# Stores and loads of x issued by SyncE in ScalarE's place, in a four-layer hybrid decoder

### What does this kernel compute?

```python
for l in range(4):
    h = rms_norm(x, pre_mix_g[l])
    u = h @ w_in[l]                                   # 1024 -> 2560
    u_conf, u_sc, u_att, u_lru = jnp.split(u, splits, axis=-1)
    y_a = conformer_conv_mixer(u_conf, ...)           # GLU, causal depthwise conv of 31 taps, group norm, swish
    y_b = short_conv_mixer(u_sc, sconv_w[l])          # B * conv3(C * x)
    y_c = moba_attention(u_att)                       # 4 heads, top-3 past blocks of 256 and the own block
    y_d = rglru_mixer(u_lru, ...)                     # conv4, RG-LRU, GeLU gate
    y = jnp.concatenate([y_a, y_b, y_c, y_d], axis=-1) @ w_out[l]
    x = x + rms_norm(y, post_mix_g[l])
    h = rms_norm(x, pre_mlp_g[l])
    m = jnp.square(jax.nn.relu(h @ mlp_w1[l])) @ mlp_w2[l]
    x = x + rms_norm(m, post_mlp_g[l])
```

### What was edited?

The two branches `xstore` and `xload` are moved from ScalarE's program to SyncE's, with the same waits and the same DMAs, at their places in the common order. The final waits for the last stores move with them. The first loads of x (tiles 0 to 2) stay where they were.

```diff
@@ sync_program
                 elif kind == "conv" and a[1:] == ("c", 0):
                     shifted(a[0], 1)
+                elif kind == "xstore":
+                    f, c = a
+                    b = f % 3
+                    to = out_d if f >= NI - 4 else xs_d
+                    sp.wait_ge(*v_x.at((f, 24, 2 * c + 1)))
+                    if f >= 3:
+                        sp.wait_ge(*d_xs[b].at(f - 3))
+                    e.dma_start(out=to[f % 4][:, 2 * c * T:(2 * c + 2) * T], in_=xb[b][:, 2 * c:2 * c + 2, :].rearrange("p c t -> p (c t)")).then_inc(*d_xs[b].up(f, 16))
+                elif kind == "xload":
+                    n = a[0] + 1
+                    f = n - 3
+                    b = n % 3
+                    if n < NI:
+                        sp.wait_ge(*d_xs[b].at(f))
+                        x_there(sp, f)
+                        if n >= 4:
+                            sp.wait_ge(*d_xs[(n - 4) % 3].at(n - 4))
+                        src = x_d if n < 4 else xs_d
+                        for c in range(4):
+                            e.dma_start(out=xb[b][:, 2 * c:2 * c + 2, :].rearrange("p c t -> p (c t)"), in_=src[n % 4][:, 2 * c * T:(2 * c + 2) * T]).then_inc(*d_xl[b].up(n, 16))
+            for f in range(NI - 3, NI):
+                sp.wait_ge(*d_xs[f % 3].at(f))
@@ scalar_program
-                elif kind == "xstore":
...
-                elif kind == "xload":
...
-            for f in range(NI - 3, NI):
-                act.wait_ge(*d_xs[f % 3].at(f))
```

### What does the profiler show before the change?

The page is one execution under the profiler, slowest core; times in us unless marked ns, Lnnn a source line. Parts: engine busy times, 40 slices in busy tenths (PEclk is TensorE's granted clock), DMA queues, the critical chain, the costliest instruction groups (busy, mean ns, idle before and its releaser), DMA issues.

```text
span 3185.5 us, 51034 instructions; the slowest of 8 cores (3169.5 to 3185.5 us)
## 1 busy us (share of the span) xinstructions
PE 3058.2 (96%) x15200; PEld 1398.0 (44%) x15200; DVE 1777.6 (56%) x3339; ACT 1487.9 (47%) x2547; POOL 781.7 (25%) x1484
## 2 busy tenths in 40 slices
PE   6699999999999999999999999999999999999987
PEld 2244444444444444444444444444444444444433
DVE  2565564645647365473655657456473655646462
ACT  3653454643445355463434546355453544546401
POOL 2022222122222222213222221222323222221221
PEclk9799999999999999999999999999999999999999
DMA  9399999899999999979999998998999999897886
GB/s 191 49 161 134 171 142 153 154 135 172 153 164 159 147 180 130 166 128 147 187 139 175 149 159 155 143 163 129 160 171 148 189 139 169 137 152 133 131 149 118
DMA packets 260822, 480.26 MB, mean 151 GB/s; under 512 B 34896, under 2 KB 56272, under 8 KB 260304
## 3 DMA queue, kind: packets, MB, share of 16 engines
q0 software_dynamic: 212544, 386.49, 82.5%
q10 hardware_dynamic: 17280, 66.07, 7.3%
q1 hardware_dynamic: 30736, 24.44, 3.1%
HBM read 812.02 MB, written 33.55 MB: 265 GB/s over the span
## 4 chain that ended last, share of the span: by engine, by line
PE 86%; DVE 5%; issue 3%; DMA 2%; ACT 2%; SPq 1%; DVEq 0%; ACTq 0%; POOL 0%; POOLq 0%
PE ps L476 32%; PE ps L664 28%; PE ps L653 7%; PE ps L478 5%; PE ps L577 3%; PE ps L595 3%; PE ps L605 2%; PE ps L515 2%; PE ps L621 1%; PE ps L638 1%; DVE sb_hid L1094 1%; DMA sb_R<-sb_gc 1%; DMA sb_wb<-w_in 1%; SPq L415 1%; DVE sb_sel L1027 1%
## 5 line engine op out<-in xcount | busy, mean ns | idle before, releaser
L459 POOL DMA_DIRECT2D sb_wb<-w x1024 | 540.3, 528 | 1730.1 <-PE ps L478 1238.6
L664 PE MATMUL ps<-sb_hid,sb_wb 128*128 128x512 bf16 x4096 | 906.4, 379 | 0.1
L476 PE MATMUL ps<-sb_hB,sb_wb 128*128 128x512 bf16 x3584 | 860.2, 380 | 14.9 <-DVE sb_hid L1096 14.0
L664 PEld LDWEIGHTS ps<-sb_hid,sb_wb 128*128 128x128 bf16 x4096 | 400.2, 98 | 477.4 <-issue 0.6
L476 PEld LDWEIGHTS ps<-sb_hB,sb_wb 128*128 128x128 bf16 x3584 | 342.4, 98 | 438.4 <-issue 62.8
L476 PE MATMUL ps<-sb_hA,sb_wb 128*128 128x512 bf16 x2016 | 485.3, 381 | 3.9 <-DMA sb_wb<-w_in 2.8
L1094 DVE TENSOR_SCALAR sb_hid<-ps 128x512 bf16<-128x512 f32 x512 | 352.4, 688 | 243.2 <-PE ps L478 240.4
L810 ACT ACTIVATE sb_pt<-ps 128x512 bf16<-128x512 f32 (+3 forms) x640 | 317.5, 531 | 314.1 <-PE ps L577 190.4
L914 ACT COPY sb_R<-ps 128x512 f32<-128x512 f32 x256 | 149.9, 585 | 571.2 <-PE ps L664 375.2
L1096 DVE TENSOR_TENSOR sb_hid<-sb_hid,ps 128x512 bf16<-128x512 bf16 x512 | 352.3, 688 | 54.3 <-DVE sb_hid L1094 1.4
L476 PEld LDWEIGHTS ps<-sb_hA,sb_wb 128*128 128x128 bf16 x2016 | 194.7, 98 | 242.5 <-issue 20.4
(11 more groups left out here) (119 smaller groups left out, 2657.1 us busy)
## 6 DMA issues: line engine op xcount, KB each, us to landing
sb_wb<-w POOLq DMA_DIRECT2D x1024, 256.0 KB, 5.8
sb_wb<-w_in POOLq DMA_DIRECT2D x320, 256.0 KB, 6.3
sb_wb<-w_out POOLq DMA_DIRECT2D x128, 256.0 KB, 5.9
xs<-sb_x ACTq DMA_DIRECT2D x48, 512.0 KB, 11.6
sb_x<-xs ACTq DMA_DIRECT2D x48, 512.0 KB, 11.2
sb_R<-sb_gc SPq DMA_DIRECT2D x512, 33.8 KB, 5.4
out<-sb_x ACTq DMA_DIRECT2D x16, 512.0 KB, 6.3
sb_qaug<-qconst SPq DMA_DIRECT2D x64, 64.0 KB, 4.5
```

Of the source, the lines that this page charges most:

```text
L459: e.dma_start(out=wb[slot][:], in_=w_d[l, j]).then_inc(*d_wb[slot].up(key, 16))
L476: e.matmul(psb[bank][:], lhsT=wt[:, kc, :], rhs=h[:, kc, :], start=(kc == 0), stop=False)
L664: q = e.matmul(psb[bank][:], lhsT=wt[:, k, :], rhs=hid[:, 8 * qt + k, :], start=(qt + k == 0), stop=(qt == 3 and k == 7))
```

### How fast was the old version?

| | before |
|---|---|
| time, median of 3 runs | 3179.52 us (3177.9 to 3181.73) |
| profiled execution: its own time / span of the slowest core | 3187.01 us / 3185.5 us |
| PE busy | 3058.2 us (96%) |
| DVE busy | 1777.6 us (56%) |
| ACT busy | 1487.9 us (47%) |
| POOL busy | 781.7 us (25%) |
| queue of GpSimd (weights), share of 16 DMA engines | 82.5%, 386.49 MB |
| queue of ScalarE (q10) | 7.3%, 66.07 MB |
| queue of SyncE (q1) | 3.1%, 24.44 MB |
| stores of x, issue to landing, median | 11.6 us (48 to `xs`), 6.3 us (16 to `out`) |
| loads of x from `xs`, issue to landing, median | 11.2 us |
| shifted copies, issue to landing, median | 5.4 us (512 of 33.8 KB) |

### What did the forecast say?

The prediction took TensorE to bound the kernel, with 86% of the chain that ended last. It summed 2 us (ScalarE's issues) and 1 us (copies) to 3 us less, 3176.5 us, with 3169 to 3185 us in 8 of 10 cases.

### Did it help?

Run time stayed within half a per cent, down by 0.46%.

| | before | after |
|---|---|---|
| time, median | 3181.53 us (first 3 runs: 3179.52) | 3169.31 us |
| ratio of after to before | | 0.9954, 95% interval 0.9933 to 0.9976 |
| profiled execution: its own time / span of the slowest core | 3187.01 / 3185.5 us | 3167.99 / 3166.4 us |
| spans of the 8 cores | 3169.5 to 3185.5 us | 3161.9 to 3166.4 us |
| PE / DVE / ACT busy, slowest core | 3058.2 / 1777.6 / 1487.9 us | 3052.4 / 1777.1 / 1487.2 us |

The kernel is 0.46% faster by the ratio (the two medians alone, 12.2 us apart, give 0.38%, inside the same interval), and its cores, which were 16 us apart, are now 4.5 us apart.

What follows compares the result with a forecast made beforehand.

Steps and rivals of the forecast that it cites:

- what TensorE's wait for the copies was worth: First shifted copies on SyncE: stores stand less among them; 1 us saved of TensorE's 7.4 us wait in 4 times.
- the second figure as a bound: ScalarE's issuing on the chain that ended last: rounds to 0%, so at most 16 us of 3185.5 us can come back.
- ScalarE freed: Stores and loads leave ScalarE: 2 us gained, a third of TensorE's 6.4 us wait for the scores' exponentials.
- The loads: On SyncE behind the second 16 copies: leave at about 1360, not 1368.31; next reader at 1393.08, so nothing waits.
- The way to slower: Second copies behind 2 MB of stores in one queue: convolution waits 0.7 us more per tile, 16 times, 3190 us; slower chance 0.16.

### Why was the prediction wrong?

The prediction expected 3 us, a time of 3176.5 us and most likely no change beyond 0.2%. Measured were 3169.31 us, 0.46% less than before, at the lower end of its range of 3169 to 3185 us.

**The main cause.** Before, ScalarE's four stores of 512 KB entered the DMA engines about 4 and 6 us after the first of SyncE's 16 shifted copies in tile 8, the first of its layer (such tiles are called tiles 0 here, the next ones tiles 1 to 3). There the copies landed after 8.9 us at the median and 13.3 us at most, and TensorE, which after the change has some 10 us between the issue of the last copy and the convolution that reads it, waited 3.68 us. After the change the stores leave after the sixteenth copy, the copies land after 4.7 us (5.5 at most), and no core has such a wait. All 38 waits of the eight cores ahead of this convolution had ended 0.24 to 0.41 us after the slowest of the 16 copies landed. It is bytes and place: with the stores where they were but a quarter of their size the kernel took 0.9958 of the time of before (0.9942 to 0.9975), the change 0.9954. With full stores issued by ScalarE itself in a gap at the end of the copies, the profiled execution took 3171.84 us, and the 13 tiles from tile 2 to the start of tile 15 took 2492.2 to 2493.8 us on the eight cores, against 2496.2 to 2508.6 before and 2491.4 to 2491.7 after the change.

**The step that failed: what TensorE's wait for the copies was worth.** The prediction named that wait and saw that the stores would stand less among the copies, but it took 1 us of the 7.4 us as saved. Measured was 17.1 us over 13 tiles on the core that set the time of the profiled execution (4.6 to 17.1 us over the eight cores, 12.2 us between the median times). Four errors stand in that term:

- It was read in the wrong tile. The sampled one was the fourth of its layer, where 17 us lie between the last copy's issue (1330.8) and the convolution (1347.89). Those tiles took 203.1 to 203.4 us before and 203.0 to 203.4 after. The wait was nearly all in tiles 0 and 1 (of the tiles 2 only tile 6 had one, 0.2 us there and 0.5 us on core 6), where the convolution comes some 10 us after the last copy. A tile 0 fell from up to 187.7 us to 181.4 us.
- The wait was larger than its row. Two more rows of the same convolution, 3.7 and 0.4 us, were put down to ScalarE; in tile 8 the 3.68 us end at 1547.29, where the slowest copy lands (1533.7 + 13.3). All three vanished together: 7.4 + 3.7 + 0.4 = 11.5 us.
- A long wait cost more than itself. During 3.7 us without a matmul TensorE's granted clock fell, stood at 0.50 (1.2 GHz) for the next 3.54 us and averaged 0.62 over 2.67 us more. The 3.68 us cost 6.34 us. The other wait of this length, 3.74 us in tile 4, was followed by 3.5 us at 0.51; the one of 2.12 us in tile 12 by 1.00, and it cost 2.2 us. The Trainium skill, page "TensorE: Matmul & The Clock Gate", Part 1, lists two states, 1.2 and 2.4 GHz; the rows of 0.50 and 1.00 agree.
- Nothing else of the copies was left to wait for, so all of it was saved, not a seventh.

The page before had shown where to look. Its chain that ended last had the copies themselves and SyncE's issuing of them with 1% of the span each, 33.3 and 31.8 us, while ScalarE's issuing rounded to 0%; the prediction used the second figure as a bound and left the first ones aside. After the change neither is among the lines of the chain.

**ScalarE freed: the mechanism is real, the term was not.** The prediction counted 2 us for the issues that leave ScalarE, a third of TensorE's wait for the scores' exponentials. With the loads alone moved the ratio was 0.9996 (0.9981 to 1.0011), and that wait was 6.4 us in 11 times before and after the whole change. Where it was in the way it did cost: with ScalarE's four stores put 2.01 us long at a busy place of its program (behind its copy of the second gate b), its issuing came onto the chain with 1%, tiles 1 to 3 were about a microsecond longer each than after the change, and the ratio was 0.9995 (0.9985 to 1.0005) although the wait for the copies had gone. In a place where ScalarE was idle the same stores left the time near that of the change.

**The loads: right.** They left about 8 us earlier after the start of the tile, and nothing waited for them in either kernel.

**The way to slower: a true mechanism whose condition was not met.** The prediction feared copies behind 2 MB of stores in one queue (its 16 times 0.7 us on 3179.5 us make 3190.7, where it wrote 3190). After the change, in tile 7, the second copies start 18.7 us after the first store (1317.94 to 1336.60), and no wait came. With SyncE's stores put behind the sixth and the eighth of the first copies, those of tile 8 landed after 12.4 us at the median (16.1 at most), a tile 0 took 190.0 to 193.8 us, and the kernel was 1.019 times as long as before. The Trainium skill, page "DMA: Bandwidth & Descriptors", section "Queues, rings and completion order", says that a DMA engine takes turns between the queues that have work for it and takes the descriptors of one queue in their order; copies hurt more by stores ahead of them in their own queue (12.4 us) than by stores in the other (8.9 us) agree with that. That this order is the reason was not shown by itself: the last of those copies was also issued some 2 us later.

**What moves the metric.** The time is that of the slowest core. Cores 3 and 0 had a span of 3169.5 and 3170.5 us before, not far from 3166 after; cores 6 and 7, with 12.0 and 11.5 us of waits ahead of this convolution against 3.6 and 4.1, had 3183.7 and 3185.5, and the longer sets the time. The change took away what spread them.

**Still open.** With the stores alone moved the kernel took 0.9966 of the time of before (0.9942 to 0.9989) and the whole change 0.9954 (0.9933 to 0.9976). The intervals overlap, one of the nine executions with the stores alone moved (3205.68 us) stands 32 us above the other eight, and the 13 tiles agree (2491.6 to 2491.8 and 2491.4 to 2491.7 us), so nothing is put down to the loads. Why of two waits on core 1 the one of 2.20 us was followed by 3.5 us at a granted clock of 0.60 and the one of 2.24 us by 1.00 is open as well. Why copies met the stores worse on some cores than on others was not tried.

### What carries over to other kernels?

Small transfers that an engine will soon wait for should be issued with no large one just ahead of them or among them, whether the large one goes through their own queue or through another engine's (both were seen here): look at their time to landing in each kind of stage, above all the slowest, and compare it with the time left to their reader, since an average over all stages hides it. When a wait can be taken away, look at what the granted clock does behind it and add that where it falls, add the rows of the same instruction that name another releaser, and look at the core that waits most. If large transfers must be moved, an engine that is idle there is the place; the engine's name matters less than the moment.

### What did the runs show of the hardware that was not expected?

- Stores issued by ScalarE delayed copies issued by SyncE from 4.7 to 8.9 us at the median and from 5.5 to 13.3 us at most, though the copies' issue took the same 575 to 584 ns. The Trainium skill, page "DMA: Bandwidth & Descriptors", section "Issuing engines are not separate DMA queues", says that DMAs of these engines interleave on the same 16 DMA engines; the trace agrees. With 128 KB for each store in place of 512 KB the median was 5.6 us. With the 512 KB stores among the copies in SyncE's own queue it was 12.4 us (16.1 at most).
- A wait of 3.68 us was followed by 3.54 us at a granted clock of 0.50 and 2.67 us at 0.62, which cost 2.66 us more. One of 2.12 us was followed by 1.00.
- Without that wait the tiles repeat from core to core within 0.1 us: tiles 4, 8 and 12 took 181.2 to 181.3, 181.4 and 181.6 us on all 8.
